# Where attention A's probabilities are transposed: TensorE, or VectorE and GpSimd

## The edit

The six turns per group leave TensorE and the bank `trans`. VectorE transposes the 32 by 32 blocks of two units at a time in place (behind the normalisation of units 1, 3 and 5), and GpSimd copies the blocks between quarters of the partitions: sixteen copies of 32x256 for units 0 and 1 into `rot`, and twice 32 copies of 32x128 for the units of tile 1 into the tiles `qraw_t` and `tok_a`. The halves of the turned probabilities are then made from SBUF. Values 0 and 1 are at pairs 14 and 15 of the attention chunk (before: 11 and 12), values 2 to 5 at pairs 8 to 11 of the next chunk (before: 2 to 5). The diff, cut to its core:

```diff
-FILLS_A = 9
+FILLS_A = 3
-TURN_STEPS = {10: 0, 11: 1}
-VALUE_STEPS = {11: 0, 12: 1}
-LATE_TURN_STEPS = {1: 2, 2: 3, 3: 4, 4: 5}
-LATE_VALUE_STEPS = {2: 2, 3: 3, 4: 4, 5: 5}
+TURN_STEPS = {13: 0, 14: 1}
+VALUE_STEPS = {14: 0, 15: 1}
+LATE_TURN_STEPS = {7: 2, 8: 3, 9: 4, 10: 5}
+LATE_VALUE_STEPS = {8: 2, 9: 3, 10: 4, 11: 5}
...
+        turned_late = [t[:, :, :].rearrange("p a n -> p (a n)").rearrange("p (b h q) -> p b h q", b=TILES, h=HPG)
+                       for t in (qraw_t, tok_a)]
+        turned_a = [rot[:, r, :] for r in range(2)] + [turned_late[r][:, b, :, :].rearrange("p h q -> p (h q)")
+                                                       for r in range(2) for b in range(TILES)]
...
+            def move_blocks(src, dst):
+
+                for i in range(QUARTERS * QUARTERS):
+                    rows, cols = [slice(v * QUARTER, (v + 1) * QUARTER) for v in divmod(i, QUARTERS)]
+                    last = nc.gpsimd.tensor_copy(dst[cols, :, :, rows], src[rows, :, :, cols])
+                return last
...
+            def move_probs_a(g):
+                pool.wait_ge(probs_turned, 3 * g + 1)
+                move_blocks(probs[:, 0:2, :].rearrange("p u (j r k) -> p r (u j) k", j=2, r=2),
+                            rot[:, :, :].rearrange("p r (h q) -> p r h q", h=HPG)).then_inc(probs_moved, 1)
+                for i, units in enumerate((probs[:, 2:4, :], probs_more[:, :, :])):
+                    pool.wait_ge(probs_turned, 3 * g + 2 + i)
+                    for r in range(2):
+                        last = move_blocks(units.rearrange("p u (r b k) -> p r b u k", r=2, b=TILES)[:, r, :, :, :],
+                                           turned_late[r][:, :, 2 * i:2 * i + 2, :])
+                    last.then_inc(probs_moved, 1)
+
+            for g in range(GROUPS):
                 rotate_a(g)
+                move_probs_a(g)
                 move_mixed(g)
...
             def values_a(u, g):
...
-                pe.wait_ge(tr_free, fill + 4 + u)
+                pe.wait_ge(pt_ready, 6 * g + u + 1)
...
+                if u < 4:
+                    last.then_inc(values_done, 1)
...
-            def first_turned(u, fill):
-                act.wait_ge(tr_done, fill + 4 + u)
-                nc.scalar.activation(pt_hi[:, u % 2, :], trans[:, :], ACT.Copy).then_inc(pt_hi_ready, 1)
+            def first_turned(u, g):
+                act.wait_ge(probs_moved, 3 * g + (1 if u < 2 else 3))
+                if u > 1:
+                    act.wait_ge(values_done, 4 * g + u - 1)
+                nc.scalar.activation(pt_hi[:, u % 2, :], turned_a[u], ACT.Copy).then_inc(pt_hi_ready, 1)
...
-                V.tensor_tensor(pt_lo[:, u % 2, :], trans[:, :], pt_hi[:, u % 2, :].bitcast(F32), ALU.subtract
-                                ).then_inc(tr_free, 1)
+                V.tensor_tensor(pt_lo[:, u % 2, :], turned_a[u], pt_hi[:, u % 2, :].bitcast(F32), ALU.subtract
+                                ).then_inc(pt_ready, 1)
...
+                        if u in (1, 3, 5):
+                            pair = probs[:, u - 1:u + 1, :] if u < 5 else probs_more[:, :, :]
+                            dve.wait_ge(probs_ready, unit + u + 2)
+                            V.transpose(pair, pair).then_inc(probs_turned, 1)
```

More of the change, by code:

```diff
@@ L315, in build @@
         v_ready = sem("v_ready")
+        probs_turned = sem("probs_turned")
+        probs_moved = sem("probs_moved")
+        values_done = sem("values_done")
         pt_hi_ready = sem("pt_hi_ready")
+        pt_ready = sem("pt_ready")
         b_turned = sem("b_turned")
@@ L516, in move_mixed @@
                 dst = rot[:, :, :].rearrange("p i (h q) -> p (i h) q", q=SEQ)
[L517 to L521, removed]
+                last = move_blocks(tok_b[:, :, :].rearrange("p t (h d) -> p t h d", h=HPG),
+                                   dst.rearrange("p h (t q) -> p t h q", t=TILES))
                 last.then_inc(mix_moved, 1)
                 pool.wait_ge(heads_taken, TILES * (group + 1))
-            rotate_a(0)
-            move_mixed(0)
-            for g in range(1, GROUPS):
+            def move_probs_a(g):
[9 more added lines that the diff above has]
+            for g in range(GROUPS):
                 rotate_a(g)
+                move_probs_a(g)
                 move_mixed(g)
@@ L670, in attention_a @@
                 if n in VALUE_STEPS:
-                    values_a(VALUE_STEPS[n], g, fill)
-                if n in TURN_STEPS:
-                    turn_a(TURN_STEPS[n], unit, fill)
+                    values_a(VALUE_STEPS[n], g)
                 if n == 6 and g == 0:
@@ L692, in scores_a, with rest_of_a, values_a @@
                 last.then_inc(scores_done, 1)
-            def turn_a(u, unit, fill):
+            def rest_of_a(n, g):
+                if n in LATE_VALUE_STEPS:
+                    values_a(LATE_VALUE_STEPS[n], g)
+            def values_a(u, g):
                 t, branch, b = TURNS_A[u]
[L697 to L718, removed]
-                pe.wait_ge(tr_free, fill + 4 + u)
+                pe.wait_ge(pt_ready, 6 * g + u + 1)
                 stat_hi = v_hi[:, branch, b, g * P:(g + 1) * P]
@@ L857, in _ @@
                 for n in range(PAIRS):
-                    rest_of_a(n, g, UNITS_A * g, FILL_A + per * g)
+                    rest_of_a(n, g)
                     gemm_pair(C_A + 1 + 2 * g, n, 0)
@@ L863, in _ @@
                     if g == 0:
-                        rest_of_a(n, GROUPS - 1, UNIT_B - UNITS_A, FILL_B - FILLS_A)
+                        rest_of_a(n, GROUPS - 1)
                     gemm_pair(C_B + 4 * g, n, 0)
@@ L1061, in attention_a_frame @@
                     if at in TURN_STEPS:
-                        first_turned(TURN_STEPS[at], fill)
+                        first_turned(TURN_STEPS[at], g)
                     split(c, n)
@@ L1144, in _ @@
                 attention_a_frame(C_A + 2 * g, g, FILL_A + per * g, UNITS_A * g)
-                mixing_frame(C_A + 1 + 2 * g, 2 * g, FILL_A + per * g)
+                mixing_frame(C_A + 1 + 2 * g, 2 * g, g)
             attention_a_frame(C_B - 1, GROUPS - 1, FILL_B - FILLS_A, UNIT_B - UNITS_A)
-            mixing_frame(C_B, 2 * (GROUPS - 1), FILL_B - FILLS_A)
+            mixing_frame(C_B, 2 * (GROUPS - 1), GROUPS - 1)
             with act.Fori(0, GROUPS - 1) as g:
```

## What the kernel has to compute

```python
o_slc = softmax(mask(q_rot @ rope(k_slc).T)) @ v_slc
o_win = softmax(mask(q_rot @ rope(k_win).T)) @ v_win
o = gates[..., 0:1] * o_cmp + gates[..., 1:2] * o_slc + gates[..., 2:3] * o_win
mix = concatenate([oa * silu(za), ob * silu(zb)], axis=-1)
x = x + rms_norm(mix @ w_out)
```

## Baseline

| | before |
|---|---|
| measured time, median of 3 (range) | 1790.21 us (1790.13 to 1791.1) |
| the profiled execution's own time | 1790.47 us |
| its span in the profile | 1788.5 us, TensorE clock 1.000 |
| TensorE busy | 1782.3 us (8102 products and transposes) |
| VectorE busy | 1130.3 us |
| ScalarE busy | 882.0 us |
| GpSimd busy | 259.2 us |
| share of TensorE in the chain that ended last | 99% |
| splits by VectorE, L1221 | 620, mean 1263 ns |
| transposes by line 706 | 96, median 271 ns |
| block copies by GpSimd, L519 | 112, mean 680 ns, median 394, longest 1378 |
| VectorE busy from 499.4 to 518.0 us | 15.34 of 18.6 us |

### Profiler output for the unedited kernel

The page is one execution under the profiler, slowest core; times in us unless marked ns, Lnnn a source line. Parts: engine busy times, 40 slices in busy tenths (PEclk is TensorE's granted clock), DMA queues, the critical chain, the costliest instruction groups (busy, mean ns, idle before and its releaser), DMA issues.

```text
span 1788.5 us, 22716 instructions
## 1 busy us (share of the span) xinstructions
PE 1782.3 (100%) x8102; PEld 1476.1 (83%) x8102; DVE 1130.3 (63%) x1190; ACT 882.0 (49%) x1200; POOL 259.2 (14%) x250
## 2 busy tenths in 40 slices
PE   9999999999999999999999999999999999999998
PEld 7888888888888888888888888888888888888886
DVE  7656656787877868655575557555755684444445
ACT  7643455464545445356445643564456554444443
POOL 2330003102121030430033103310331000000000
PEclk9999999999999999999999999999999999999999
DMA  8866677656555565666666656666666666667665
GB/s 293 254 195 188 189 232 226 177 155 176 152 173 162 159 176 155 183 192 190 171 192 193 194 166 191 197 189 175 189 190 194 182 190 219 208 206 211 214 203 206
DMA packets 184264, 344.76 MB, mean 193 GB/s; under 512 B 15216, under 2 KB 19568, under 8 KB 184176
## 3 DMA queue, kind: packets, MB, share of 16 engines
q1 hardware_dynamic: 183456, 342.58, 65.6%
q10 hardware_dynamic: 720, 0.93, 0.1%
HBM read 339.27 MB, written 4.19 MB: 192 GB/s over the span
## 4 chain that ended last, share of the span: by engine, by line
PE 99%; DMA 0%; ACT 0%; SPq 0%; DVE 0%; ACTq 0%; issue 0%
PE acc L570 31%; PE acc L576 31%; PE acc L573 31%; PE acc L801 1%; PE trans L587 1%; PE trans L706 1%; PE scores L790 0%; PE scores L647 0%; DMA raw<-in_w_in 0%; PE scores L691 0%; PE scores L689 0%; PE scores L690 0%; PE heads L725 0%; PE heads L724 0%; PE heads L723 0%; PE scores L599 0%
## 5 line engine op out<-in xcount | busy, mean ns | idle before, releaser
L1221 DVE TENSOR_TENSOR w_parts<-raw,w_parts 128x1024 fp32r<-128x1024 f32 x620 | 782.4, 1263 | 579.2 <-ACT w_parts L909 577.9
L909 ACT ACTIVATE w_parts<-raw 128x1024 fp32r<-128x1024 f32 x620 | 656.6, 1059 | 662.6 <-PE acc L576 649.8
L570 PE MATMUL acc<-w_parts,x_parts 128*128 128x512 f32 x2424 | 950.9, 392 | 0.3 <-DVE w_parts L1221 0.3
L576 PE MATMUL acc<-w_parts,x_parts 128*128 128x512 f32 x2424 | 944.5, 390 | 0.0
L573 PE MATMUL acc<-w_parts,x_parts 128*128 128x512 f32 x2424 | 943.6, 389 | 0.0
L576 PEld LDWEIGHTS acc<-w_parts,x_parts 128*128 128x128 f32 x2424 | 455.0, 188 | 96.4
L573 PEld LDWEIGHTS acc<-w_parts,x_parts 128*128 128x128 f32 x2424 | 455.4, 188 | 92.2
L570 PEld LDWEIGHTS acc<-w_parts,x_parts 128*128 128x128 f32 x2424 | 455.3, 188 | 92.1 <-issue 0.7
L519 POOL COPY rot<-tok_b 32x256 f32<-32x256 f32 x112 | 76.1, 680 | 566.9 <-DVE tok_b L1570 562.6
L481 POOL TENSOR_TENSOR rot<-tok_a,trig 128x512 f32<-128x512 f32 x18 | 30.6, 1699 | 358.2 <-ACT tok_a L1004 188.2
L1560 DVE RECIPROCAL mixed<-mixed 128x256 f32<-128x256 f32 x32 | 55.9, 1748 | 0.5
(11 more groups left out here) (233 smaller groups left out, 816.0 us busy)
## 6 DMA issues: line engine op xcount, KB each, us to landing
raw<-in_w_in SPq DMA_DIRECT2D x478, 512.0 KB, 3.7
raw<-in_w_out SPq DMA_DIRECT2D x128, 512.0 KB, 4.3
raw<-in_w SPq DMA_DIRECT2D x16, 512.0 KB, 4.6
x_tok<-in_x SPq DMA_DIRECT2D x16, 256.0 KB, 5.1
xt_raw<-in_x_t SPq DMA_DIRECT2D x7, 512.0 KB, 5.7
wpost<-in_post_w SPq DMA_DIRECT2D x8, 256.0 KB, 4.9
out<-y SPq DMA_DIRECT2D x3, 512.0 KB, 2.8
out<-y SPq DMA_DIRECT2D x5, 256.0 KB, 2.1
```

The costliest lines, as they stand in the source:

```text
L570: nc.tensor.matmul(o, stat_hi, mov_hi, start=(k == 0), stop=False)
L576: last = nc.tensor.matmul(o, stat_lo, mov_hi, start=False, stop=(k == KB - 1))
L909: nc.scalar.activation(w_hi[:, n % SPLIT_SLOTS, :, 0:width], raw[:, n % RAW_SLOTS, :, 0:width], ACT.Copy).then_inc(hi_ready, 1)
L1221: V.tensor_tensor(w_lo[:, s, :, 0:width], raw[:, n % RAW_SLOTS, :, 0:width], w_hi[:, s, :, 0:width].bitcast(F32), ALU.subtract).then_inc(l ...
```

## Expected

TensorE was taken to bound the kernel: 1790.2 us less 10.4 us for 24 turns gives 1779.8 us, plus 1 us for small waits; likeliest 1781 us, range 1778.5 to 1790.

## On the chip

New time over old: 1.0094, so slower.

The changed kernel takes 1807.38 us (median of four runs, 1806.38 to 1808.14) against 1790.26 us before: a ratio of 1.0094 (95% interval 1.0081 to 1.0107), slower by 17.1 us. The forecast was 1781 us in a range of 1778.5 to 1790.

What follows compares the result with a forecast made beforehand.

Steps and rivals of the forecast that it cites:

- TensorE sets the time, and taking 24 turns off it saves 10.4 us: TensorE's queue: busy 1782.3 of 1788.5 us; each turn of probabilities (four transposes) costs about 0.43 us, 24 save 10.4 us.
- The copies for token tile 0 end between 488 and 491 us, and their use fits or costs a microsecond per group: GpSimd's sixteen copies for units 0 and 1: end at 488 to 491 us; halves add 1.3; at most a microsecond per group.
- The 64 short copies for tile 1 need perhaps 11 us of free time, which should be found by 518 us: GpSimd's copies for values 2 to 5: perhaps 11 us of free time between 489 and 518 us; should fit.
- The way to the other side: VectorE blocks GpSimd; values 2 to 5 start 5 us late per group, 26 us waits, 1806 us; slower-side chance 0.15.

## Looking back

### Why the prediction was wrong

The change made the kernel slower, by 17.1 us (1807.4 us against 1790.3 us), because tile 1's value products stood at a step that GpSimd's 64 short copies per group don't reach, and the program lets even the first of these products wait for all 64. With those steps two pairs later and nothing else altered, the kernel took 1787.8 us: 19.6 us of the loss hang on this one place. Two smaller terms complete the sum. With VectorE's block transposes left out as well, 1781.1 us: another 6.7 us hang on them. The rest is the saving: 1790.3 - 10.4 + 19.6 + 6.7 = 1806.2 us, and 1.1 us of small waits that are still in that last kernel. What this sum tests is its saving, since 19.6 and 6.7 us are differences of measured times: 1781.1 - 1.1 = 1780.0 us is 10.3 us under the time before.

Point by point:

- *TensorE sets the time, and taking 24 turns off it saves 10.4 us.* Right. The kernel with tile 1's values two pairs later and without block transposes took 9.2 us less than the one before and still waited 1.1 us at the value products.
- *The copies for token tile 0 end between 488 and 491 us, and their use fits or costs a microsecond per group.* The end was right: they ran from 483.3 to 493.6 us in a group that stood 4.0 us later, so to 489.6 us on the scale of before. They weren't what TensorE waited for. ScalarE, which makes the high half, stood until 494.2 us behind VectorE's mask of the next unit, and VectorE was late because the block transposes (1.25 us each), and splits of 1.4 us where they took 1.23, lay ahead of that mask. The forecast reckoned only with GpSimd's arrival. The loss was 1.6 us at the first value product of a group and 0.6 us at the second. Without the block transposes the first was gone and 0.5 us of the second stayed; what makes the second was not tested.
- *The 64 short copies for tile 1 need perhaps 11 us of free time, which should be found by 518 us.* This is the step that failed. They need 21 us: a free copy of 32x128 takes 0.29 us and comes 0.33 us behind the last, where 11 us would be 0.17 us each. I had halved the cost of a long copy because a short one moves half as many elements. A long copy comes 0.43 us behind the last, so halving the elements saves a quarter. Another 13.5 us were spent while VectorE's two-input operations ran, 10.7 us of them beside its splits of the weights. Before the change VectorE was busy for 22.9 of the 29 us from 489 to 518 us, so that even 11 us fitted only if copies ran beside its work, and for this the forecast had no reckoning. Neither part alone reaches the step, by an estimate from these numbers: from 489.6 us the pace alone would end at 510.7 us and 11 us with 13.5 us of waiting at 514.1 us, while tile 1's first value product was due at 522.7 us on the scale of before and its two halves take 1.3 us. The copies took 34.6 us and ended at 528.2 us, 524.3 on the scale of before, and not by 518. With the same bytes in 32 long copies per group they took 25.2 us and the kernel 1790.6 us; with the 32 copies into `tok_a` left out the kernel took 1788.8 us.
- *When the copies count as arrived.* The forecast took the 64 copies as one block, and so does the program: ScalarE waits for a count that is raised behind the last of them. The first two value triples of tile 1 read `qraw_t` alone, which was complete at 520.6 us, 7.6 us before that count and 2 us before ScalarE began to stand. By this reading a count of its own for `qraw_t` should take the third wait away with the steps and copies as they are; no kernel was run with it.
- *What a late arrival costs.* The standing was 3.0 us per group. Behind it, in the second group, nine products came 0.41 us apart, not 0.23, at a granted clock of 0.66 in that stretch, 1.6 us more. 4 x 4.6 = 18.5 us, near the 19.6 us that the later steps gave back. The forecast had no term for the clock. The Trainium skill, "TensorE: Matmul & The Clock Gate", section "Part 1: The HAM clock gate", says that TensorE runs at half its clock after it has been idle. The trace shows this at the gap of 3.0 us, where products came 0.43 us apart, and no fall at those of 1.6 us.
- *The way to the other side*, 1806 us with values 2 to 5 late by 5 us per group, came within 1.4 us of the measurement. That closeness is luck in part. Its 5 us per group at tile 1 were 3.0 us of standing and 1.6 us of slow clock, which it had no term for, and its reason was only partly right: VectorE kept GpSimd out for 13.5 of 34.6 us, and the copies' own pace was the larger part.

No kernel was run with fewer splits, so that 10.7 us lie beside splits is read from the trace, and what their absence would give back is not shown.

### What to carry to other kernels

A transpose moved off the bounding engine is only worth its time if the other engine's pieces arrive by the step that uses them: count its instructions at the pace seen for that shape, not its bytes, and add the time in which another engine's operations keep it out. Look too at what the consumer waits for: a count raised behind the last of many pieces makes the first consumer wait for pieces that it doesn't read (here 7.6 us of copies). Where the consumer's step is free to move, put it behind that end; here two pairs later turned 17.1 us of loss into 2.5 us of gain. Two waits in one loop are in series: taking away the first brings TensorE to the second sooner, so their prices can't be read separately, as the kernel without block transposes showed (first wait gone, the wait at tile 1's first value product grown to 3.2 us, only 4.4 us won).

### What the hardware showed that was not expected

- GpSimd copies between quarters of the partitions: 0.29 us for 32x128 and 0.39 us for 32x256, with starts 0.33 and 0.43 us apart. Beside a 1.2 us split of VectorE one copy of 32x128 takes 1.18 to 1.38 us; beside VectorE's reciprocal it takes the usual 0.29 us.
- VectorE loses less by it: splits took up to 1.44 us beside the copies, and 1.22 to 1.23 us from 475 to 500 us of the kernel before, where GpSimd was idle.
- After 3.0 us without a product the granted clock was 0.66 in the next five microseconds, and 0.59 when the gap was about as long (3.2 us waited) in the kernel without block transposes. After gaps of 1.6 us it stayed at 1.00. The slow stretch cost 1.6 us in every group of the change, and 2.8 to 3.0 us in three of four groups in the kernel without block transposes.
- VectorE's block transpose of 128x1024 took 1.25 us in place, the same as from one tile to another before.
